# A hybrid decoder trunk: four sample state updates moved behind the z projection, and the gate scaling behind the next keys

**Trace summary.** One profiled execution on the slowest core, in us unless ns is written; L12 is line 12 of the kernel. 1 busy time (PEld: TensorE's weight loads), 2 busy tenths in 40 slices (PEclk: granted clock), 3 DMA queues, 4 the chain that ended last, 5 costly groups with the idle time before them and its releaser, 6 DMA issues.

```text
span 1487.7 us, 27808 instructions; the slowest of 8 cores (1478.4 to 1487.7 us)
## 1 busy us (share of the span) xinstructions
PE 1380.8 (93%) x8392; PEld 653.7 (44%) x8392; DVE 809.4 (54%) x1472; ACT 666.2 (45%) x1285; POOL 411.0 (28%) x390
## 2 busy tenths in 40 slices
PE   4689899999999999999999999999998999999996
PEld 2344454444444444444444444444443445444452
DVE  2342632668675668675668675667674222224425
ACT  3445423565655555655555655555653111112212
POOL 3121001434343434343434343434342000000001
PEclk9899999999999999999999999999999999999998
DMA  9697007456767688766689767689669725826406
GB/s 178 152 189 127 19 19 158 144 155 201 181 188 185 154 205 227 180 189 183 153 204 232 178 189 182 154 209 233 175 192 247 172 89 136 183 85 202 164 21 207
DMA packets 135995, 246.90 MB, mean 166 GB/s; under 512 B 9099, under 2 KB 48907, under 8 KB 135834
## 3 DMA queue, kind: packets, MB, share of 16 engines
q1 hardware_dynamic: 95758, 205.70, 45.3%
q0 software_dynamic: 40096, 39.41, 19.0%
HBM read 191.11 MB, written 94.11 MB: 192 GB/s over the span
## 4 chain that ended last, share of the span: by engine, by line
PE 79%; issue 5%; DMA 5%; ACT 5%; DVE 4%; POOL 1%; SPq 1%; ACTq 0%; DVEq 0%; POOLq 0%
PE PJ L573 29%; PE PJ L589 8%; PE CU L638 4%; PE NUM L705 4%; PE PJ L910 3%; PE CU L910 3%; PE PJ L860 2%; ACT to L994 2%; PE NUM L860 2%; PE CU L860 2%; PE SN L910 2%; PE CU L812 1%; PE TP L670 1%; DMA ring<-w_in 1%; PE PJ L812 1%
## 5 line engine op out<-in xcount | busy, mean ns | idle before, releaser
L573 PE MATMUL PJ<-ring,hnT 128*128 128x512 bf16 x2256 | 522.2, 379 | 37.1 <-ACT to L994 34.7
L573 PEld LDWEIGHTS PJ<-ring,hnT 128*128 128x128 bf16 x2256 | 214.1, 97 | 302.9 <-issue 64.9
L1327 DVE SCALAR_TENSOR_TENSOR Cst<-Cst,decb,CU 128x512 f32<-128x512 f32 x256 | 179.8, 744 | 113.6 <-PE CU L638 111.9
L1598 POOL TENSOR_SCALAR to<-to 128x512 f32<-128x512 f32 x64 | 95.5, 1492 | 307.5 <-ACT to L994 307.5
L1068 ACT ACTIVATE Cbf<-Cst,decb 128x512 bf16<-128x512 f32 x256 | 170.3, 714 | 7.6 <-DVE Cst L1325 5.1
L1110 ACT ACTIVATE GR<-zs,sm 128x512 f32<-128x512 f32 x64 | 46.2, 722 | 214.8 <-POOL sm L1605 214.8
L1581 POOL CAST Csb<-Css 128x2048 bf16<-128x2048 f32 x64 | 120.8, 1887 | 0.0
L589 PE MATMUL PJ<-hnT,ring 128*128 128x512 bf16 x512 | 115.2, 379 | 0.1
L1601 POOL TENSOR_TENSOR zs<-to,zs 128x512 f32<-128x512 f32 x64 | 81.3, 1270 | 84.7 <-ACT zs L994 84.7
L1340 DVE SCALAR_TENSOR_TENSOR Css<-Css,decb,CU 128x512 f32<-128x512 f32 x128 | 89.5, 741 | 0.0
L1572 POOL TENSOR_SCALAR rs<-ss 128x1 f32<-128x1 f32 (+1 forms) x34 | 6.6, 193 | 281.0 <-ACT sqy L1196 192.8
(11 more groups left out here) (305 smaller groups left out, 2151.0 us busy)
## 6 DMA issues: line engine op xcount, KB each, us to landing
Css<-sC SPq DMA_DIRECT2D x64, 1024.0 KB, 8.9
C_s<-Css SPq DMA_DIRECT2D x64, 1024.0 KB, 6.1
ring<-w_in POOLq DMA_DIRECT2D x28, 1024.0 KB, 14.5
yTs<-ysp SPq DMA_DIRECT2D x32, 512.0 KB, 6.9
xt<-xp SPq DMA_DIRECT2D x16, 512.0 KB, 8.0
ysp<-yTb SPq DMA_DIRECT2D x16, 512.0 KB, 5.2
ypS<-ypsp SPq DMA_DIRECT2D x32, 256.0 KB, 5.3
xr<-xp SPq DMA_DIRECT2D x16, 512.0 KB, 5.6
```

Source lines behind the costliest of these rows:

```text
L573: ins = e.matmul(out=b[:, :], lhsT=hnT[:, kc, c0:c1], rhs=w[:, kc, :], start=(kc == 0), stop=(kc == 7))
L1327: e.scalar_tensor_tensor(out=cst[:, dc, :], in0=cst[:, dc, :], scalar=decb[:, 4 * c + h:4 * c + h + 1], in1=CU[dc % 2][:, :], op0=ALU.mult ...
L1598: e.tensor_scalar(out=to[:, :], in0=to[:, :], scalar1=1.0, scalar2=None, op0=ALU.add).then_inc(*own.up())
```

**Timings so far.**

| what | value |
|---|---|
| median of 3 runs | 1486.78 us (1486.42 to 1487.52) |
| profiled execution: its time, and the span of its slowest core | 1489.27 us, 1487.7 us |
| PE busy | 1380.8 us, 93% of the span |
| DVE busy | 809.4 us, 54% |
| ACT busy | 666.2 us, 45% |
| POOL busy | 411.0 us, 28% |
| share of the chain that ended last: PE, issue, DMA, ACT, DVE | 79%, 5%, 5%, 5%, 4% |
| 360 to 560 us: PE busy, DVE, ACT, granted clock | 190.87, 135.38, 113.38 us, 1.00 |
| 560 to 760 us: PE busy, DVE, ACT, granted clock | 189.38, 139.75, 116.27 us, 1.00 |

**Computes.**

```python
s = jnp.einsum('bhtd,bhsd->bhts', q, k) * w_intra
num = jnp.einsum('bhts,bhsv->bhtv', s, v) + w_inter[..., None] * jnp.einsum('bhtd,bhdv->bhtv', q, C)
h = num / jnp.maximum(jnp.abs(den), jnp.exp(-m_t))[..., None]
C_new = decay[..., None, None] * C + jnp.einsum('bhsd,bhsv->bhdv', kw, v)
...
h = ((h - mu) * lax.rsqrt(var + EPS)).reshape(B, T, MLSTM_WIDTH) * mh_norm_g.astype(f32)
y_mlstm = jax.nn.sigmoid(o) * h.astype(x.dtype) * jax.nn.silu(z_m)
```

**Modification.** On TensorE a chunk's order after the scores was: transposes of the previous chunk's yln, sample update, z, prompt numerator. It becomes: z, sample update, transposes, prompt numerator; the sample numerator stays behind the prompt's. The two PJ banks are taken in the new order. VectorE adds the four sample updates in the order 0, 2, 3, 1 instead of 0, 1, 2, 3, so the one in the PJ bank comes last. ScalarE evacuates z before it evacuates the transposes, and scales the gate of chunk c (gate_norm) only after it has evacuated the keys of chunk c + 1; the last chunk of a head keeps its place. The store of the sample states waits for the update that is now last.

```diff
--- before.py
+++ after.py
@@ -430,13 +430,13 @@
                 pj(("k", h, c), "A", ("k", h))
             pj(("v", h, c), "A", ("v", h))
             tp(("k", h, c))
-            if c > 1:
-                tp(("y", h, c - 1))
             if c == 15:
                 pj(("k", h, 16), "A", ("k", h))
             pj(("o", h, c), "A", ("o", h))
+            pj(("z", h, c), "A", ("z", h))
             pj(("su", h, c), "D")
-            pj(("z", h, c), "A", ("z", h))
+            if c > 1:
+                tp(("y", h, c - 1))
     tp(("y", NH - 1, 16))
     tp(("y", NH - 1, 0))
     P3_FIRST = len(pj_free)
@@ -766,10 +766,10 @@
                 tokens("k", h, 16)
             tokens("o", h, c)
             scores(h, c)
+            tokens("z", h, c)
+            sample_update(h, c)
             if c > 1:
                 y_transpose(h, c - 1)
-            sample_update(h, c)
-            tokens("z", h, c)
             mlstm(h, c)
             sample_num(h, c)
             chunk_update(h, c, 0)
@@ -864,7 +864,7 @@
         def first_banks(dc):
 
             if dc == 0:
-                e.wait_ge(act_pj, pj_free[P3_FIRST - 1][1])
+                e.wait_ge(act_pj, pj_read(("z", NH - 1, 16)))
                 e.wait_ge(dve_pj, pj_read(("su", NH - 1, 16)))
             if dc == 1:
                 y_transpose(NH - 1, 16)
@@ -1082,6 +1082,7 @@
             if c < 16:
                 keys(h, c)
             if c > 1:
+                gate_norm(h, c - 1)
                 cast(h, c, 0)
                 cast(h, c, 1)
             copy_out(("v", h, c), vt[c % 2][:, :], func=AF.Copy)
@@ -1096,11 +1097,15 @@
             else:
                 e.wait_ge(pool_G, CH(h, c) - 1)
             copy_out(("o", h, c), to[:, :], func=AF.Tanh, scale=0.5)
+            copy_out(("z", h, c), zs[:, :], func=AF.Silu)
             if c > 1:
                 y_out_T(h, c - 1)
-            copy_out(("z", h, c), zs[:, :], func=AF.Silu)
             if c % 4 == 2 and c < 14:
                 mask_v(h, c // 4 + 1)
+            if c == 16:
+                gate_norm(h, 16)
+
+        def gate_norm(h, c):
             e.wait_ge(pool_G, CH(h, c))
             e.wait_ge(pool_rstd, CH(h, c))
             if c > 1:
@@ -1331,7 +1336,7 @@
             cst = Css[(CH(h, c) - 1) % NSC]
             key = ("su", h, c)
             e.wait_ge(pool_cs, CH(h, c))
-            for r in range(4):
+            for r in (0, 2, 3, 1):
                 if r == 1:
                     e.wait_ge(pe_pj, pj_done(key))
                 else:
@@ -1678,7 +1683,7 @@
 
         def state_out(h, c):
             i = CH(h, c) - 1
-            e.wait_ge(dve_cu, cus_pos(h, c, 3) + 1)
+            e.wait_ge(dve_pj, pj_read(("su", h, c)))
             e.dma_start(out=state_rows(C_s, h, c), in_=Css[i % NSC][:]).then_inc(C_out[i % NSC], 16)
 
         def y_spill(h, g):
```

**Effect.** The kernel needs nearly the same time, 0.3% less.

In a series of 15 runs of each kernel the median went from 1488.06 us to 1483.95 us; the ratio is 0.997, with a 95% interval of 0.9962 to 0.9977. The change makes the kernel faster by about 0.3%. In some executions the cores of one die ran at a lower granted clock (four of the 15 after, one of the 15 before); the medians include them, the ratio leaves them out. The profiled execution's slowest core has a span of 1482.0 us, where it was 1487.7 us.

What follows compares the result with a forecast made beforehand. TensorE was taken to bound the head stage. 3 us gained (0.05 us times 60 chunks) and 3 us lost in first and last chunks summed to about zero: 1486 us, range 1477 to 1495.

Steps and rivals of the forecast that it cites:

- The removed wait comes back under another name: TensorE, head stage: z's 30.6 us wait for tanh goes; the prompt numerator waits for VectorE's first state update instead, sum about zero.
- The size of the new chain: From the scores to the first matmul of the prompt numerator: 3.53 us after the change against 3.58 us before.
- the time from VectorE's release to the matmul: Last term of the new chain, before the prompt numerator: 0.25 us, read from tanh's end to z.
- Times 60 chunks: Head stage: the chain's 0.05 us less per chunk, taken for 60 chunks, gains 3 us.
- the first chunk's loss: First chunk of a head has no transposes to hide: estimated 0.3 us lost in each of four heads.
- The statistics come later, and the moved gate scaling absorbs it: VectorE's statistics start some 0.6 us later; gate scaling behind the next keys absorbs that in ordinary chunks.
- The loss in a head's last chunk: No next keys to project there, so later statistics are not absorbed: estimated 0.5 us lost in each of four heads.
- The order of the updates: VectorE, behind z: the chain counted 0.48 us to VectorE's start and 0.75 us for the first state update.

**Why the prediction was right in its range and wrong in its sum.**

The prediction said 1486 us, in a range of 1477 to 1495, with the sum of all steps about zero. The measured 1483.95 us lies in the range, but the kernel is faster by 4.1 us (ratio 0.997, 0.9962 to 0.9977), not unchanged. That the number is so near is in part luck: the largest gain and the largest loss were both missing from the sum.

**The main cause of the outcome.** The gain comes from the place of the gate scaling, not from z. In the kernel before, ScalarE scaled the gate of a chunk ahead of the next key copy, and the key transposes on TensorE waited about 0.11 us for that copy in every chunk. With that part moved alone the kernel took 1480.6 us against 1485.85 us, ratio 0.9966 (0.9954 to 0.9978): all that the whole change gives. With z ahead of the updates but the gate scaling left in place, it took 1510.73 us, ratio 1.0172. From the first scores to the last chunk's state update the heads took 865.94 us before, 860.61 us with the gate scaling moved alone and 858.85 us with the whole change. So the reordering of z adds 1.8 us in the heads on top of the moved gate scaling, and loses about 3 us at the start of the merge, where a load now comes late. With that load issued earlier the whole change took 1478.46 us on the chip where the gate scaling alone took 1480.6 us.

**The removed wait comes back under another name: right.** The prediction held that the 30.6 us of waiting for the tanh would turn into a wait of the prompt numerator for VectorE's first state update. The trace shows just that. The 30.6 us left out the first part of the heads; over all 64 chunks the wait for the tanh was 34.7 us, and the new wait is 29.9 us.

**The size of the new chain: mis-sized by 0.10 us.** The chain from the scores to the prompt numerator was summed to 3.53 us, against 3.58 before; it measures 3.43. The term that failed is the time from VectorE's release to the matmul: 0.25 us was taken over from the z projection behind ScalarE's tanh, and 0.15 us is what the numerator takes (744.12 to 744.27). The chain of waits of the kernel after has it as this:

```profile
743.38 0.75 DVE Css L1345
744.13 0.14 issue
744.27 0.38 PE NUM L702
```

**Times 60 chunks: wrong, and near by luck.** The prediction multiplied one chunk's gain by 60. Only 10 chunks of a head had 3.58 us before. Chunks 2, 6 and 10 had 3.29 us, chunk 1 had 3.19 and chunk 15 had 3.13, and all have 3.43 or 3.44 now. Per head, 10 times 0.15 gained and 3 times 0.14, 0.24 and 0.31 lost, with 0.23 gained in chunk 16, makes about 0.8 us at the most frequent distances. Summed over all 64 chunks of the two traces, the stretch from the scores to the first state update went from 318.1 to 316.3 us, 1.8 us. The prediction's two terms for it, 3 us gained and 4 times 0.3 lost in the first chunks, also make 1.8 us: too small a gain per chunk met too many chunks. It had priced the first chunk's loss (0.3, measured 0.24) and not that of the other four.

**The statistics come later, and the moved gate scaling absorbs it: right, but it was taken as only that.** Without the move the kernel is 25 us slower than before. The loss in a head's last chunk was put at 0.5 us in each head, 2 us; it measures 0.25 us ahead of chunk 16's scores and about 0.3 us behind its state update (6.23 and 6.56 us to the next head's key transposes), 1.9 us in all. The main step that failed is that the gate scaling got no gain of its own: from the state update to the next key transposes an ordinary chunk went from 4.01 to 3.90 us, and the sum of these stretches from 317.6 to 309.7 us, 7.9 us. The end of the key copy in the timeline of before, 0.14 us ahead of the transposes, would have shown it (754.57 and 0.67 us make 755.24, the transposes start at 755.38), although the groups of waits list only 0.7 us there.

**What was not foreseen: the start of the merge.** From the first prompt state update of the last chunk to the second use of the pooled branch's load (L897) it was 9.60 us before (1125.54 to 1135.14) and is 12.90 us after (1117.04 to 1129.94), 3.3 us lost, 2.4 of them ahead of the first use (1129.18 before, 1123.06 after). The order in which transfers are issued has turned round. Before, SyncE's queue and GpSimd's issue:

```profile
1113.70 0.38 SPq L1682 DMA_DIRECT2D C_s<-Css  x1
1114.17 3.18 SPq L1704 DMA_DIRECT2D ypS<-ypsp  x4
```

```profile
1114.98 0.99 POOL L1568 DMA_DIRECT2D ring<-wbm  x1
```

After:

```profile
1106.31 0.38 SPq L1687 DMA_DIRECT2D C_s<-Css  x1
1106.78 3.15 SPq L1709 DMA_DIRECT2D ypS<-ypsp  x4
```

```profile
1105.14 0.99 POOL L1573 DMA_DIRECT2D ring<-wbm  x1
```

With z ahead, the gate product on GpSimd is done earlier against the store of the sample states, which waits for the updates. So the 1 MB of weights starts ahead of the store and the load. The time to landing rose from 5.5 to 14.3 us for the store and from 8.3 to 13.1 us (median of four) for the load. After:

```profile
C_s<-Css SPq DMA_DIRECT2D x1, 1024.0 KB, 14.3
ypS<-ypsp SPq DMA_DIRECT2D x4, 256.0 KB, 13.1
```

TensorE waits 2.0 us for it, and its clock falls, so that the 8 matmuls take 3.53 us instead of 1.89:

```profile
1123.06 3.53 PE L897 MATMUL PJ<-ypS,ring 128*128 128x512 bf16 x8 [2.04 <-DMA ypS<-ypsp]
```

With the load issued ahead of that store the wait is gone, and on one chip the kernel took 1480.76 us against 1484.89 us. That the late load costs the time is shown by this. That the weights' head start is what makes the transfers slow is read from traces. With the gate scaling moved alone the weights go out behind the store, as before, and it lands after 5.9 us; with the load issued first and long landed, the weights still go out ahead of the store, and it takes 14.5 us:

```profile
C_s<-Css SPq DMA_DIRECT2D x1, 1024.0 KB, 14.5
```

No run changed the order of weights and store by itself.

**The books.** The heads are measured as above, the merge's start from the last chunk's state update to the second use of the load, both on the slowest core of each trace (us):

```
kernel                               heads   merge's   sum against   median against
                                             start     before        before
before                               865.94    9.60
gate scaling moved alone             860.61    9.61      -5.3          -5.3
whole change                         858.85   12.90      -3.8          -4.1
whole change, load earlier           858.83    9.80      -6.9          -7.4
z ahead, gate scaling not moved      886.33   14.26     +25.1         +24.9
whole change, old order of updates   872.58   13.69     +10.7         +10.5
```

Each median is compared with that of the kernel before in the same series. In a second trace of the whole change the slowest core has 858.83 and 14.57 us, so the loss at the merge varies from run to run; it also varies from core to core.

**The order of the updates** on VectorE (the one in the projection bank last) was in the sum by its first term alone. It carries more: with the old order and all else of the change, the kernel took 1496.39 us, ratio 1.0071 (1.0055 to 1.0087), since the second matmul of the prompt's state update then waits for its bank.

**What to carry to other kernels.**

Before a wait of some 30 us is booked as gain, read which instruction will stand at the same bank next and how long its chain is, and count how many of the repeated stages really have the distance of the one that was read: here 10 of 16. Look at in-order queues for a short copy that another engine needs and that stands behind a long chain; such a wait may not show in the groups of waits, and removing it gave as much as the whole change here. When a stage gets shorter, check which transfers at its end now start in another order: 3.3 of the 7.1 us that the heads gained were lost there.

**What the runs showed of the hardware that was not expected.**

**A small VectorE operation can take six times as long beside GpSimd.** The operation on 128x1 elements that follows the statistics' inputs (L1422 before, L1427 after; duration in ns, minimum, median, maximum):

```profile
L1422 DVE SCALAR_TENSOR_TENSOR sm<-sm,wcol x64: 206/1278/1317, 263.5 to 1126.0; 128x1 f32<-128x1 f32 x64
```

```profile
L1427 DVE SCALAR_TENSOR_TENSOR sm<-sm,wcol x64: 211/214/220, 263.8 to 1117.7; 128x1 f32<-128x1 f32 x64
```

Before, it started together with GpSimd's product of the gates (1.27 us, both at 762.11 in one chunk) and ended with it. After, the product runs beside VectorE's state updates, which read PSUM and keep their 0.75 us. The Trainium skill, "SBUF — State Buffer", section "SBUF: two separate sides", states that VectorE operations with two SBUF inputs and GpSimd operations that read SBUF take a shared port pair as an exclusive lock for the whole instruction; the traces agree, with 1278 against 214 ns. This is most of the 71.5 us by which VectorE's busy time fell. No gain is tied to it here: with the gate scaling moved alone, VectorE's busy time stayed at 809.3 us, the operation's median at 1278 ns, and the kernel was as fast as with the whole change.

**The granted clock fell after a short wait.** From 1123 to 1127 us after the change it was 0.57 on average; from 1123.2 to 1126.5 us it was 0.50, the lower of its two levels of 1.2 and 2.4 GHz, after TensorE had been busy for 2.26 of the 5 us before and had waited 2.0 us at the end of them:

```profile
1123.00:1127.00 4.00, 3.94 (x14) 1.64 (x15) 0.84 (x3) 0.04 (x1) 2.81 (x4) 0.57 1.03 290
```

In the kernel before, with waits of 0.4, 0.3 and 1.6 us at the same place, it stayed at 1.00. The Trainium skill, "TensorE: Matmul & The Clock Gate", section "What's actually happening", states that the clock follows how busy the array has been and that idling halves it; the row from 1123 us agrees. The length of the wait alone does not decide it: in the same execution core 5 waited 1.26 us for this load and its clock fell, core 4 waited 1.25 us and kept it. The 8 matmuls behind it took 3.51 us on core 5 and 1.89 us on core 4.

On the slowest core the drop made the 8 matmuls 1.6 us longer (3.53 less 1.89); 0.9 us of that are left at the second use of the load, where other waits became shorter (5.96 us between the two uses before, 6.88 after).

**A matmul starts 0.25 or 0.15 us behind its release, and the releasing engine does not decide which.** The z projection (L573) started 0.25 us behind the end of ScalarE's tanh in all 64 chunks before (759.13 to 759.38 in one). A projection of the same line that waits for VectorE starts 0.26 us behind it (QM of L1382 ends at 458.50, L573 starts at 458.76, after). The prompt numerator starts 0.15 us behind VectorE's update in all 64 chunks after (744.12 to 744.27), and with z ahead but the gate scaling not moved, the key transposes start 0.15 us behind ScalarE's key copy (742.60 to 742.75).

In the program a projection waits first for its bank and then for its weights, while the numerator and the transposes wait last for what released them here. That the second wait makes the 0.1 us is a guess; no run tried it.
